# The head loop's fillers in another order, with a fifteenth slot for the weight units

### What is the reference?

```python
x = x + 0.5 * SwiGLU_a(RMSNorm(x))
x = x + Mixer_l(RMSNorm(x))
x = x + 0.5 * SwiGLU_b(RMSNorm(x))
...
# HGRN2, in chunks of 16 tokens
att = jnp.where(causal, jnp.einsum('bntha,bnsha->bnhts', qe, ke), 0.0)
o_intra = jnp.einsum('bnhts,bnshv->bnthv', att, v)
def step(S, xs):
    qe_c, kd_c, v_c, dec_c = xs
    o_c = jnp.einsum('btha,bhav->bthv', qe_c, S)
    S = dec_c[..., None] * S + jnp.einsum('btha,bthv->bhav', kd_c, v_c)
    return S, o_c
o = o * lax.rsqrt(jnp.mean(o * o, axis=-1, keepdims=True) + RMS_EPS) * g_out
return (o * silu(g_raw)), s_fin
...
# mixer of layer 0: attention heads and recurrence heads, one output projection
y = jnp.concatenate([o_a, o_b], axis=-1) @ w_out
```

### Which lines change?

The fillers of the head loop stand in another order. The sampled token's value products go from step 6 to step 3, the gate's turns and the recurrence's output from steps 6 and 5 to step 4, the sum of squares and the sample's turn to step 5, and the products of the end states from step 4 to step 6, with VectorE's steps on them in step 7. The first unit of the output projection is multiplied in step 7 instead of 8, into banks 4 and 5, and the first turns of x go to banks 6 and 7. The units get a fifteenth slot, where the recurrence's factors lay, and the convolution's tiles move away from it. Slot 10 no longer waits for the gate's turns but for the recurrence's output. The last 8 units are loaded from SyncE's queue alone, and the last unit's two roundings and its products are cut in halves.

```diff
-MID_RAW, ALL_RAW = 5, 14
+MID_RAW, ALL_RAW, LAST_ALONE = 5, 15, 8
...
-    return n >= N_MID + ALL_RAW and n % 2 == 1
-
-_first = [12, 0, 1, 3, 4, 2, 5, 6, 7, 11, 8, 10, 13]
+_first = [12, 0, 1, 3, 4, 2, 5, 6, 7, 11, 8, 10, 14, 13]
 _later = [12, 0, 9, *_first[2:]]
 assert sorted(_later) == list(range(ALL_RAW))
...
-        raw_at = [R(40) + U_B * i for i in range(MID_RAW)] + [at_x + U_B * i for i in range(4)] + [at_w + 17408 + U_B * i for i in range(2)] + [at_mid + (3 + i) * U_B for i in range(3)]
+        raw_at = [R(40) + U_B * i for i in range(MID_RAW)] + [at_x + U_B * i for i in range(4)] + [at_w + 17408 + U_B * i for i in range(2)] + [at_mid + (3 + i) * U_B for i in range(3)] + [at_t]
...
-            nc.scalar.activation(t_hi[HI_SLOT[n]][:, 0:chunks * width], t_raw[RAW_SLOT[n]][:, 0:chunks * width], ACT.Copy).then_inc(S("unit_hi"), 1)
+            first = 0
+            if n == N_T - 1:
+                first = chunks * width // 2
+                nc.scalar.activation(t_hi[HI_SLOT[n]][:, 0:first], t_raw[RAW_SLOT[n]][:, 0:first], ACT.Copy).then_inc(S("last_hi"), 1)
+            nc.scalar.activation(t_hi[HI_SLOT[n]][:, first:chunks * width], t_raw[RAW_SLOT[n]][:, first:chunks * width], ACT.Copy).then_inc(S("unit_hi"), 1)
...
+            first = 0
+            if n == N_T - 1:
+                first = chunks * width // 2
+                nc.vector.wait_ge(*step("last_hi", 1))
+                nc.vector.tensor_tensor(t_lo[RAW_SLOT[n]][:, 0:first], t_raw[RAW_SLOT[n]][:, 0:first], t_hi[HI_SLOT[n]][:, 0:first], ALU.subtract) \
+                    .then_inc(S("last_lo"), 1)
             nc.vector.wait_ge(*step("unit_hi", n + 1))
-            nc.vector.tensor_tensor(t_lo[RAW_SLOT[n]][:, 0:chunks * width], t_raw[RAW_SLOT[n]][:, 0:chunks * width],
-                                    t_hi[HI_SLOT[n]][:, 0:chunks * width], ALU.subtract).then_inc(S("unit_lo"), 1)
+            nc.vector.tensor_tensor(t_lo[RAW_SLOT[n]][:, first:chunks * width], t_raw[RAW_SLOT[n]][:, first:chunks * width],
+                                    t_hi[HI_SLOT[n]][:, first:chunks * width], ALU.subtract).then_inc(S("unit_lo"), 1)
...
-                     11: (("state_mm", 1),), 8: (("sample_mm", 1),), 10: (("g_turned", 1),), 13: (("mix_lo_done", 2),), 9: (("unit_used", N_OUT + 3),)}
+                     11: (("state_mm", 1),), 8: (("sample_mm", 1),), 10: (("ot_mm", 1), ("v_spread", 2), ("kd_ready", 1)), 14: (("sample_turned", 1),), 13: (("mix_lo_done", 2),), 9: (("unit_used", N_OUT + 3),)}
...
-                if t == STEPS - 2:
-                    highs(16)
...
+                if t == STEPS - 2:
+                    highs(16)
+                if t == 5:
...
-                if t == 5:
+                if t == 4:
+                    act.wait_ge(*step("g_turned", 1))
+                    act.activation(g_t[:].rearrange("p h t -> p (h t)"), bank[6][:, 0:BH * W], ACT.Copy).then_inc(S("g_t_kept"), 1)
                     act.wait_ge(*step("ot_mm", 1))
                     act.activation(o_b[:].rearrange("p h t -> p (h t)"), bank[5][:, 0:BH * W], ACT.Square).then_inc(S("o_squared"), 1)
-                if t == 6:
-                    act.wait_ge(*step("g_turned", 1))
-                    act.activation(g_t[:].rearrange("p h t -> p (h t)"), bank[6][:, 0:BH * W], ACT.Copy).then_inc(S("g_t_kept"), 1)
-                if t == 7:
+                if t == 5:
                     act.wait_ge(*step("sample_turned", 1))
                     act.activation(mix_hi[:, 0:BH, WP:W], bank[7][:, 0:BH].unsqueeze(2), ACT.Copy).then_inc(S("mix_hi_done"), 1)
+                if t == 6:
                     act.wait_ge(*step("o_gated", 1))
                     act.activation(mix_hi[:, BH:2 * BH, :], o_b[:], ACT.Copy).then_inc(S("mix_hi_done"), 1)
...
-                if t == 5:
-                    dve.wait_ge(*step("s_old_loaded", 16))
-                    dve.wait_ge(*step("state_kept", 1))
-                    for h in range(BH):
-                        dve.wait_ge(*step("end_mm", h // 2 + 1))
-                        for k, old in enumerate((state, s_old)):
-                            at = h % 2 * 2 * P + k * P
-                            dve.scalar_tensor_tensor(s_new[:, h, k, :], old[:, h, :], decay[:, h, k:k + 1], bank[6 + h // 2][:, at:at + P], op0=ALU.mult, op1=ALU.add) \
-                                .then_inc(S("state_step"), 1)
-                if t == 7:
+                if t == 4:
+                    dve.wait_ge(*step("sample_mm", 1))
+                    dve.tensor_tensor(o_own[:], bank[7][0:HEADS, :].rearrange("p (h v) -> p h v", v=VDIM),
+                                      const("ident", HEADS, slice(0, HEADS)).unsqueeze(2).to_broadcast([HEADS, HEADS, VDIM]), ALU.mult).then_inc(S("sample_kept"), 1)
+                if t == 6:
...
-                if t == 6:
-                    lows(15)
-                    dve.wait_ge(*step("sample_mm", 1))
-                    dve.tensor_tensor(o_own[:], bank[7][0:HEADS, :].rearrange("p (h v) -> p h v", v=VDIM),
-                                      const("ident", HEADS, slice(0, HEADS)).unsqueeze(2).to_broadcast([HEADS, HEADS, VDIM]), ALU.mult).then_inc(S("sample_kept"), 1)
-                if t == 7:
+                if t == 5:
                     dve.wait_ge(*step("mix_hi_done", 1))
                     dve.tensor_tensor(mix_lo[:, 0:BH, WP:W], bank[7][:, 0:BH].unsqueeze(2), mix_hi[:, 0:BH, WP:W], ALU.subtract).then_inc(S("mix_lo_done"), 1)
+                if t == 7:
+                    dve.wait_ge(*step("s_old_loaded", 16))
+                    dve.wait_ge(*step("state_kept", 1))
+                    for h in range(BH):
+                        dve.wait_ge(*step("end_mm", h // 2 + 1))
+                        for k, old in enumerate((state, s_old)):
+                            at = h % 2 * 2 * P + k * P
+                            dve.scalar_tensor_tensor(s_new[:, h, k, :], old[:, h, :], decay[:, h, k:k + 1], bank[6 + h // 2][:, at:at + P], op0=ALU.mult, op1=ALU.add) \
+                                .then_inc(S("state_step"), 1)
+                if t == 6:
                     dve.wait_ge(*step("mix_hi_done", 2))
                     dve.tensor_tensor(mix_lo[:, BH:2 * BH, :], o_b[:], mix_hi[:, BH:2 * BH, :], ALU.subtract).then_inc(S("mix_lo_done"), 1)
-                if t == 8:
-                    lows(16)
+                if t == STEPS - 2:
+                    lows(15)
...
-                    dve.tensor_tensor(xs, xs, bank[6 + i][win, :], ALU.add).then_inc(S("x_step"), 1)
+                    dve.tensor_tensor(xs, xs, bank[(6 if no else 4) + i][win, :], ALU.add).then_inc(S("x_step"), 1)
...
-                dve.tensor_tensor(x_gained[:, 4 * i:4 * i + 4, :], bank[4 + i][:, 0:4 * W].rearrange("p (c t) -> p c t", t=W),
+                dve.tensor_tensor(x_gained[:, 4 * i:4 * i + 4, :], bank[(4 if no else 6) + i][:, 0:4 * W].rearrange("p (c t) -> p c t", t=W),
...
-                wait("state_kept", 1)
-                wait("v_kept", BLOCKS)
+                wait("g_t_kept", 1)
+                wait("mix_lo_done", 1)
...
+
+            def sample_products():
                 wait("lat_t_kept", 1)
-                wait("state_step", 2 * BH)
+                wait("v_kept", BLOCKS)
                 for c in range(CC):
                     done = mm(bank[7][0:HEADS, :], lat_t[:, c, :], w_ukv[:, c, HEADS * NOPE:], start=c == 0, stop=c == CC - 1)
                 done.then_inc(S("sample_mm"), 1)
+
+            def gate_turns():
                 wait("g_gated", 1)
+                wait("state_kept", 1)
                 for h in range(BH):
                     done = turned(bank[6][:, h * W:(h + 1) * W], z_g[:, h * DK:(h + 1) * DK], ident[win, win])
                 done.then_inc(S("g_turned"), 1)
...
                 wait("x_step", 2 * no + i + 1)
+                if no == 0:
+                    wait("state_step", 2 * BH)
                 for k in range(4 * i, 4 * i + 4):
-                    done = turned(bank[4 + i][:, k % 4 * W:(k % 4 + 1) * W], x_tok[:, k * P:(k + 1) * P], ident[win, win])
+                    done = turned(bank[(4 if no else 6) + i][:, k % 4 * W:(k % 4 + 1) * W], x_tok[:, k * P:(k + 1) * P], ident[win, win])
...
-                unit(n, [(bank[6 + int(T_UNITS[n][0][-1])][win, :], slice(0, W))], mix_hi, mix_lo, not last_half, last_half, within=within)
+                unit(n, [(bank[4 + int(T_UNITS[n][0][-1])][win, :], slice(0, W))], mix_hi, mix_lo, not last_half, last_half, within=within)
...
                     att_products()
+                    sample_products()
                 if t == 4:
+                    gate_turns()
+                    output_products()
+                if t == 5:
+                    gate_products()
+                    sample_turn()
+                if t == 6:
                     end_products()
-                if t == 5:
-                    output_products()
-                if t == 6:
-                    gate_products()
-                if t == 7:
```

(42 more changed lines are left out.)

### What does the profiler show before the change?

How to read it: one execution, slowest core, us unless ns; L and a number is a source line. 1 busy time by engine, 2 the same in 40 slices (tenths; PEclk the granted TensorE clock), 3 DMA queues, 4 the chain that set the end, 5 groups by cost and what they waited for, 6 DMA issues and landing times.

```text
span 912.5 us, 15895 instructions; the slowest of 8 cores (899.9 to 912.5 us)
## 1 busy us (share of the span) xinstructions
PE 874.9 (96%) x5694; PEld 695.9 (76%) x5694; DVE 680.5 (75%) x794; ACT 515.8 (57%) x618; POOL 63.0 (7%) x64
## 2 busy tenths in 40 slices
PE   4999999999999999999989999999999999989996
PEld 4999999999999999977765675567666766546673
DVE  5789995446999766547525764988989898979885
ACT  5655553213555534354314664877787778768773
POOL 0000000000000000253331420000000000100000
PEclk9999999999999999999998988999999999999998
DMA  8413232432233183394476457999999999999992
GB/s 242 112 75 117 93 99 87 134 99 70 94 109 102 67 239 93 104 286 154 125 223 211 153 209 228 325 348 344 335 333 344 344 329 334 345 345 321 344 369 62
DMA packets 34975, 190.41 MB, mean 209 GB/s; under 512 B 4626, under 2 KB 4684, under 8 KB 18386
## 3 DMA queue, kind: packets, MB, share of 16 engines
q1 hardware_dynamic: 24018, 121.57, 40.4%
q10 hardware_dynamic: 7200, 52.43, 16.8%
q0 software_dynamic: 3680, 15.38, 5.5%
HBM read 188.02 MB, written 0.89 MB: 207 GB/s over the span
## 4 chain that ended last, share of the span: by engine, by line
PE 84%; issue 5%; DVE 4%; DMA 4%; ACT 2%; POOL 1%; DVEq 0%; SPq 0%; ACTq 0%; POOLq 0%
PE banks L694 13%; PE banks L696 13%; PE banks L695 13%; PE banks L1870 6%; PE banks L1872 6%; PE banks L1871 6%; PE banks L522 6%; PE banks L524 6%; PE banks L523 6%; DVE sb_t_lo L661 2%; DMA sb_pg_w<-in_cache,sb_page_row 1%; PE banks L2273 1%; DMA sb_x<-in_x 1%; DMA sb_t_raw<-in_w_t 1%; DMA sb_pg_s<-in_cache,sb_page_row 1%
## 5 line engine op out<-in xcount | busy, mean ns | idle before, releaser
L661 DVE TENSOR_TENSOR sb_t_lo<-sb_t_raw,sb_t_hi 128x2048 fp32r<-128x2048 f32 (+2 forms) x131 | 293.2, 2263 | 24.8 <-ACT sb_t_hi L652 24.3
L652 ACT ACTIVATE sb_t_hi<-sb_t_raw 128x2048 fp32r<-128x2048 f32 (+2 forms) x131 | 246.6, 1896 | 73.2 <-PE banks L696 38.2
L694 PE MATMUL banks<-sb_t_hi,sb_x_hi 128*67 128x512 f32 (+1 forms) x336 | 127.4, 379 | 3.8 <-DVE sb_t_lo L661 3.1
L696 PE MATMUL banks<-sb_t_hi,sb_x_lo 128*67 128x512 f32 (+1 forms) x336 | 126.8, 377 | 0.0
L695 PE MATMUL banks<-sb_t_lo,sb_x_hi 128*67 128x512 f32 (+1 forms) x336 | 126.7, 377 | 0.0
L524 PE MATMUL banks<-sb_a_hi,sb_w_lo 128*128 128x258 f32 x352 | 99.8, 283 | 0.0
L522 PE MATMUL banks<-sb_a_hi,sb_w_hi 128*128 128x258 f32 x352 | 99.5, 283 | 0.2 <-DVE sb_a_lo L1321 0.2
L523 PE MATMUL banks<-sb_a_lo,sb_w_hi 128*128 128x258 f32 x352 | 99.4, 282 | 0.0
L1870 PE MATMUL banks<-sb_sum_hi,sb_w_hi 128*128 128x258 f32 x288 | 82.1, 285 | 3.8 <-DVE sb_gate L1337 2.2
L1871 PE MATMUL banks<-sb_sum_lo,sb_w_hi 128*128 128x258 f32 x288 | 81.5, 283 | 0.0
L1872 PE MATMUL banks<-sb_sum_hi,sb_w_lo 128*128 128x258 f32 x288 | 81.4, 283 | 0.0
(11 more groups left out here) (413 smaller groups left out, 1879.9 us busy)
## 6 DMA issues: line engine op xcount, KB each, us to landing
sb_t_raw<-in_w_t SPq DMA_DIRECT2D x77, 1024.0 KB, 18.9
sb_t_raw<-in_w_t ACTq DMA_DIRECT2D x50, 1024.0 KB, 23.3
sb_w_raw<-in_w_group SPq DMA_DIRECT2D x36, 512.0 KB, 3.6
sb_raw<-in_w SPq DMA_DIRECT2D x16, 384.0 KB, 3.6
sb_raw<-in_w SPq DMA_DIRECT2D x16, 320.0 KB, 4.8
sb_raw<-in_w SPq DMA_DIRECT2D x8, 512.0 KB, 7.6
sb_x<-in_x SPq DMA_DIRECT2D x4, 516.0 KB, 11.1
sb_t_raw<-in_w_t SPq DMA_DIRECT2D x2, 768.0 KB
```

Source lines behind the costliest of these rows:

```text
L652: nc.scalar.activation(t_hi[HI_SLOT[n]][:, 0:chunks * width], t_raw[RAW_SLOT[n]][:, 0:chunks * width], ACT.Copy).then_inc(S("unit_hi"), 1)
L661: nc.vector.tensor_tensor(t_lo[RAW_SLOT[n]][:, 0:chunks * width], t_raw[RAW_SLOT[n]][:, 0:chunks * width], t_hi[HI_SLOT[n]][:, 0:chunks * ...
L694: nc.tensor.matmul(out, token_hi(k), wh, start=first and i == 0, stop=False)
L696: mm = nc.tensor.matmul(out, token_lo(k), wh, start=False, stop=last and i == len(parts) - 1)
```

### What were the times without the change?

| | before |
|---|---|
| time, median of 3 runs | 910.33 us (907.6 to 914.93) |
| profiled execution: time, span of its slowest core (core 0) | 914.09 us, 912.5 us |
| spans of the 8 cores | 899.9 to 912.5 us |
| mean granted TensorE clock, core 0 / core 1 | 0.986 / 0.995 |
| TensorE, VectorE, ScalarE busy, share of the span | 96%, 75%, 57% |
| `unit_hi` on ScalarE (L652), 131 times | 1896 ns each |
| core 0, 570 to 600 us: DMA share, GB/s | 1.00, 331 |
| core 0, 650 to 700 us: DMA share, GB/s | 1.00, 335 |

### What happened to the run time?

The edit cost 0.54% of the run time.

The changed kernel took 915.43 us (median of 20 runs) against 910.39 us for the kernel before in the same session. The ratio is 1.0054, with a 95% interval of 1.004 to 1.0068: slower by half a per cent. The profiled executions differ less (914.7 us against 914.09 us), with core 3 the slowest at 913.2 us: the one of before lies 3.7 us above its median, and its slowest core began the head loop at 519.1 us, core 3 now at 513.9 us. In one execution further down, that of the last experiment, six of the eight cores took over 2,070 us, so only the other two are read.

A forecast was written before the change was run, and what follows sets the result against it. The prediction took DMA transfers to bound the stream behind the head loop. Of 12.1 us lost there in the loop, 7 us recovered plus 3 us in the tail made 10 us, so 900 us, range 891 to 909.

The forecast's parts named there:

- the 7 us that the loads gain in the loop: Head loop: earlier slots and a fifteenth recover 4 + 3 of 12.1 us lost transfer time; all 7 reach the end.
- The tail's 3 us: After the last loads: cutting the last unit saves 2.1 us; one queue brings the unit before it about 1 us sooner.
- The 4 us in the loop: Head loop before 555.7 us: first output unit one step up, so heads fill 4 us of chain on VectorE and ScalarE.
- Half clock: Head loop: TensorE was read as running part of the starved stretch at half clock (0.66); no term in the sum.
- The way to slower that I named: Loop's end: late end states hold back the last output unit and, by their store, the next; about 915 us; over 1% slower 0.07.

The follow-up runs named there:

- the last experiment: Changed kernel plus 80 products of 128 x 14 by 14 columns, eight at each of ten places in the head loop; ratio 1.0109 to the kernel before.

### Why was the prediction wrong?

I had forecast 900 us, 1% faster, in a range of 891 to 909; the kernel took 915.43 us, 0.54% slower (1.004 to 1.0068).

**The main cause of the outcome.** The new order of the head loop, and not the fifteenth slot, the queue or the cut unit: with the order changed alone the kernel took 1.004 times the time before (1.0013 to 1.0066), with all the rest changed alone 1.0011 (0.9987 to 1.0034). The order brings two costs, and on the slowest core they are about equally large. First, thin products now stand side by side, and on some cores TensorE's clock falls to 1.2 GHz for 17.1 us in the middle of the loop, on 2 of 8 in the changed kernel's trace. Second, the products of the end states now come last, so the store of the end states, over which the first weight unit behind the loop is rounded, lands late, and TensorE waits 1.75 to 4.77 us for it. From the first scores to the first step on x the two cores whose clock fell took 52.4 and 53.7 us and the other six 45.2 to 48.3 us, against 46.4 to 49.0 us before, and the metric is the slowest core. With four dense products added to the loop and the store moved out of the way, no core's clock fell, the loop took 45.7 or 45.8 us on all 8, and the ratio was 0.9984 (0.9944 to 1.0025).

The Trainium skill, "TensorE: Matmul & The Clock Gate", Part 1 (the HAM clock gate), has the array's clock halved when idle and released by activity. By that rule a busy engine would have kept 2.4 GHz; the trace differs: core 3 was busy 10.00 of 10 us in each stretch from 520 to 550 us and stood at a granted clock of 0.50 from 540 to 550 us, and the measurement decides.

**How the slowest core's loss is made up.** From the first scores to the first turn of the feed-forward's inner product it took 49.0 + 21.5 = 70.5 us before (core 0) and 53.7 + 22.6 = 76.3 us after (core 3), 5.8 us more. An estimate from the traces: 17.1 us at half clock cost 7.1 us (51.2 us for the loop against 44.1 us, both with the store out of the way); before, 10.2 us of it on core 0 cost about 3.9 us (it took 49.0 us for the loop, cores with 3.4 us at half clock 46.4 us, so 2.6 us for 6.8); that is 3.2 us more for the clock. The wait behind the store is 2.99 - 0.57 = 2.4 us, the fall of the clock right behind it 22.6 - 21.5 = 1.1 us. Against these stand 2.01 - 0.69 = 1.3 us of waits in the loop that went. Together 5.4 of the 5.8 us.

**The stream behind the loop is bound by transfers, so all of the 7 us that the loads gain in the loop reach the end.** This is the step of the sum that failed first. A DMA share of 1.00 behind the loop was read as the bound of the time. The loads did get their lead: ScalarE, which had waited 4.2 to 22.2 us per core for units to land, waited for none after, and the last unit landed 905.9 - 891.5 = 14.4 us ahead of the last step on x instead of 905.4 - 895.1 = 10.3 us. But TensorE had products in hand. From the first inner turn to the last step on x the slowest cores took 315.8 us before and 315.7 us after, and TensorE idled 5.1 us of it in both. Only two cores, neither the slowest, had taken longer before, by 1.1 and 1.6 us, with a wait of 1.0 and 1.2 us behind units that had come late; more was not to be had there. A row of before said so in the same window in which I read the end of the loads: from 885 to 912 us TensorE was still busy for 20.25 us, with the loads over after some 10.

**The tail's 3 us** (from cutting the last unit in two and loading the last units from one queue). Nothing came of them for the same reason: TensorE was busy for 20.00 of 20 us from 880 to 900 us, before and after, so an earlier or shorter rounding had nothing to shorten. From the last step on x to the end it was 7.1 to 7.3 us on every core, before and after.

**The 4 us in the loop, in which the chain hung on VectorE and ScalarE, fill with heads.** Right in kind, too large: of those 4 us TensorE had idled only 2.01 us, on every core, and core 3 still had a wait of 0.69 us after, so 1.3 us were gained there. The loop's quickest cores went from 46.4 to 45.2 us, and to 44.1 us with the store out of the way; but the 46.4 us hold 3.4 us at half clock and the others none, so the gain in the loop's time is not that of the waits alone.

**Half clock.** I had read that TensorE stood at 0.66 for a stretch of the loop, and then left it as a constant. It was a term that the change could move: from 10.2 us at most in the loop, in pieces of up to 6.8 us, to 17.1 us in one. From the first to the last score core 3 took 36.4 us, core 5, whose clock stayed up, 30.1 us, and the slowest cores before 32.0 us.

**The way to slower that I named.** It was that the late end states hold back a unit through their store, for a time of about 915 us. The mechanism came: on the slowest core the store landed 6.06 us after its issue, where it took 3.1 us before, and TensorE waited 3.0 us for the step on x behind it. With the fall of the clock right behind it, it is about half of the loss on that core; the longer fall in the loop, which I had not counted, is the other half, so it is in part luck that the time came out as named. How the two share the 5 us of the metric isn't settled. With the store alone put right the ratio was 1.0018 (0.999 to 1.0046). With the clock alone held in the loop, by ten dense products that cost 3.6 us, it was 1.0078, about 1.004 without their cost, so no better than the order alone. Only with both gone did it fall to that of before.

### What carries over to other kernels?

A DMA share of 1.00 over a ring of slots says that the loads never pause, not that they are the bound of the time: look at which engine waits for them, whether that wait reaches the engine that sets the time, and whether the loads end well ahead of the last product. When fillers are put in another order, look at what each gives TensorE to do and keep thin products apart by dense ones that are there anyway; then compare the granted clock core by core, since the slowest core sets the time and a mean hides it. Before a result is made later, follow what lies over its tile: here a store that had been hidden came to stand ahead of the next stage.

### What did the runs show of the hardware?

- TensorE fell to half clock with no gap in its work (core 0, 533.4 to 550.5 us), and whether it did depended on the core: 2 of 8 in one execution, 5 of 8 in another with the same order. Before, it had been 3.4 to 6.8 us at a time in this loop, on all 8 cores, and 3.4 to 10.2 us in all.
- Ten products of 128 x 128 by 244 columns, 3.6 us in all, held the clock on all 8 cores; four did when the store was also moved. Eighty of 14 by 14 in the same places did not, on either core that could be read. With the new order and no dense products, 12 of 24 profiled cores fell for 10.2 us or more; with them, none of 16.
- In or right behind a wait of TensorE of 1.6 to 4.8 us for the store, 18 of 24 profiled cores fell to half clock for 3.4 to 6.8 us; with the wait down to 0.57 us, none of 16.
- On the second chip all eight cores stood at a granted clock of 0.8125 for long stretches of the stream, with the kernel before at 945.12 us there against 910.39 us on the first. The Trainium skill, "TensorE: Matmul & The Clock Gate", Part 1, tells of a peak-current limiter that takes a whole die to 13/16 once three of its cores run dense products.
